# Stick breaking's queries with tokens stationary, in a two-layer decoder trunk on eight cores

## The chip, the cores and the metric

One Trainium2 chip, eight cores, one program. Each core computes the output of its own 128 tokens (OWN) and recomputes what it needs of the earlier ones; no core talks to another. The metric is device time in microseconds of the slowest core, the median of the runs.

Engines: TensorE (PE in the rows; PEld is its weight load), VectorE (DVE), ScalarE (ACT), GpSimd (POOL) and SyncE (SP), whose queue issues nearly all transfers. TensorE's clock is granted at one of two levels, 1.2 and 2.4 GHz; the rows give it as a share of 2.4.

## The reference, cut to what matters

Two layers: native sparse attention, then stick breaking, each followed by a SwiGLU FFN; RMSNorm before each, residual adds, a last RMSNorm. The part that the change touches is stick breaking's projection and scores, for 16 heads of 64:

```python
q, k, v = jnp.split(h @ w_in, 3, axis=-1)          # w_in: 1024 x 3072
q = q * (HEAD_DIM ** -0.5)
z = einsum('bqhd,bhkd->bhqk', q, k)
log_1m_beta = where(before, -softplus(z), 0.0)
suffix = cumsum(log_1m_beta, reverse=True) - log_1m_beta
a = where(before, exp(-softplus(-z) + suffix), 0.0)
mix = einsum('bhqk,bhkd->bqhd', a, v) @ w_out
```

Only the queries of the core's own 128 tokens are needed; keys and values are needed for the last 320 tokens (RECENT), beyond which the weights have vanished. (A flag, computed in the kernel, says whether they have; if not, a slower whole path runs. It doesn't here.)

## The kernel before, in words

All products are in fp32 accuracy by splits: an operand x is written as a high part (a cast to fp32r, on ScalarE) and a low part (x minus high, on VectorE), and three fp32r matmuls high x high, high x low and low x high are added in PSUM.

Activations stand with features on partitions: XH and XL are [128, 8 tiles of 128 features, tokens]. A weight matrix is stored in *strips*: 128 output columns, 8 tiles of 128 input rows, 512 KB. A strip is loaded to W (class `Strips`, line 320, on SP), cast to WHI (line 326, ScalarE), subtracted to WLO (line 331, VectorE), and multiplied (line 144): the strip's tile is stationary, the tokens stream, 320 columns for RECENT, 128 for the own tokens (LAST). W, WHI and WLO have two slots each, so SP waits with the load of strip s for VectorE's split of strip s-2, and ScalarE waits with the cast for TensorE's product of strip s-2.

Stages, in order: sparse attention's front, its attention, the residual projection, `ffn` (its 22 hidden tiles in chunks of 8, 8 and 6; each chunk first multiplies strips of w1 and w3 in turn, then eight strips of w2, of 384 KB in the last chunk), and `recent_stick_and_tail`. Within a stage each engine has a queue of its own, written out by hand in program order; stages are separated by a barrier.

In `recent_stick_and_tail` (from line 3385) a pair j of heads (eight pairs) takes three strips: keys, values, queries, in that order (in the last pair keys, queries, values). Their outputs go round three PSUM banks. Around them, per pair:

- `scores` (lines 3921, 3922): two matmuls a head, the queries q1 against the keys, 320 columns
- `sigmoids` (ScalarE, 3570, 3574): keep = sigmoid(-z), beta = sigmoid(z); GpSimd cuts both at the diagonal (3694)
- `weights` (VectorE, 3753 to 3760): a scan multiplies keep up, then beta times the scan
- `turn` (3937): three transposes of values and of each head's weights, `keep_turned` copies them from PSUM (3743)
- `products` (3949): weights times values; `drain` (3768) writes the mix of the pair

The queries of a pair come out of PSUM with features on partitions: `queries_high` (3561, two ScalarE instructions) and `queries_low` (3728, two on VectorE) split them.

The *tail* is the output projection and the second layer's FFN for the own 128 tokens, with tokens stationary: 74 pieces of weights (512 KB each) come through a ring (3504), are cast and subtracted into six slots (3591, 3781) and stream against 128 tokens in matmuls of 512 columns (3972), two halves, three products each. The ring has PREFETCHED = 15 places: 12 in the unused left half of the columns of H, XH and XL ("lstrided"), three in "lflat". SP issues the first 15 pieces one behind each strip of stick breaking from the third on. The first four pieces are split during the pairs and the first four multiplied around the last pair's products; then `add_h` (3980) adds the residual, and the rest follows.

Of the kernel before, what the change touches and what calls it, by code (L numbers as in the profile page):

```python
# [16 lines left out]
F32 = mybir.dt.float32  # L17
# [511 lines left out]
def ffn(nc, m, tag, span, w1, w3, w2, norm, next_norm):  # L529
# [2852 lines left out]
PREFETCHED = 15  # L3382


def recent_stick_and_tail(nc, m, tag, span, norm, w_in, tail_w, final_gain, out, stored):
# [16 lines left out]
    q1 = put("q1", [P, 2, P], F32R)  # L3402
    at = put("at", [P, 2, nt, P])
    beta = put("beta", [P, 2, nt * P])
# [3 lines left out]
    assert o <= m.big + 6 * t  # L3408
    mix_hi = m.at(f"lmixhi{tag}", m.big + 6 * t, [P, KT, P], F32R)
    mix_lo = m.at(f"lmixlo{tag}", m.big + 7 * t, [P, KT, P], F32R)  # L3410
    splits_at = [m.big + 8 * t, m.big + 10 * t, m.big + 12 * t, m.big + 14 * t, m.st, m.st + 2 * t]
# [6 lines left out]
    strided = m.at(f"lstrided{tag}", m.base, [P, 3 * KT, SEQ])  # L3418
    strided_r = m.at(f"lstridedr{tag}", m.base, [P, 3 * KT, SEQ], F32R)
    flat = m.at(f"lflat{tag}", m.big + 16 * t, [P, 3, 2, HALF])  # L3420
    ring = [strided[:, 2 * i:2 * i + 2, 0:HALF] for i in range(12)] + [flat[:, i] for i in range(3)]
# [10 lines left out]
    def feature_block(first, k0, k1_):  # L3432
# [5 lines left out]
    (k_hi, k_done, k_free, q_hi, q_done, v_done, z_ready, kept_ready, kept_cut, beta_ready, beta_cut, scanned, a_ready, turned,  # L3438
     kept, values, drained, one, ended, counted, flagged, pool_begun) = sems(
        nc, f"s{tag}", "khigh", "kdone", "kfree", "qhigh", "qdone", "vdone", "zready", "keepready", "keepcut", "betaready",  # L3440
# [20 lines left out]
    def strip_out(s):  # L3461

        return m.PS[:, s % 3, :]
# [7 lines left out]
    def turn_psum(j, which):  # L3471
        return m.PS[:, END_BANK_TURN + turn_index(j, which) % 2, 0:nt * P]

# [9 lines left out]
    def strip_index(j, which):  # L3483
        return 3 * j + position(j, which)

    def position(j, which):

        return (0, 2, 1)[which] if j == PAIRS - 1 else which

    def source(j, at_position):  # L3490
        return strip_of(w_in, (1, 2, 0)[position(j, at_position)] * PAIRS + j)
# [8 lines left out]
    with nc.Block() as block:  # L3500
        @block.sync
        def _(sp):
# [3 lines left out]

            for s in range(3 * PAIRS):
# [15 lines left out]
        def _(act):  # L3523
            def split(j, at_position):
                s = 3 * j + at_position
                if j < PAIRS:
                    st.split_high(act, s, s % 2, s // 2 + 1)

            def strip_ready(j, which):
                s = strip_index(j, which)  # L3530
                act.wait_ge(st.multiplied, s + 3)
                return strip_out(s)
# [22 lines left out]
            def queries_high(j):  # L3555
                q = strip_ready(j, 2)
                if j:

                    act.wait_ge(z_ready, 2 * j)
                for h in range(2):  # L3560
                    last = nc.scalar.activation(q1[own(h), h, :], q[own(h), 0:P], ACT.Copy, scale=QSCALE)
                last.then_inc(q_hi, 1)

            def sigmoids(j, h):
# [6 lines left out]
                if i >= 2:  # L3571

                    act.wait_ge(turned, turn_index(j - 1, h + 1) + 1)
                nc.scalar.activation(beta[:, i % 2, 0:n], z_psum(i), ACT.Sigmoid).then_inc(beta_ready, 1)
# [56 lines left out]
            norm.high_parts(act, lambda which: split(0, which))  # L3631
            keys_high(0)
            split(0, 2)
            values_kept(0)
            split(1, 0)
            for j in range(PAIRS - 1):
                last_pair = j == PAIRS - 2
                queries_high(j)
                split(j + 1, 1)
                sigmoids(j, 0)  # L3640
                keys_high(j + 1)
                split(j + 1, 2)
                if last_pair:
                    queries_high(j + 1)
                else:
                    values_kept(j + 1)
                sigmoids(j, 1)
# [7 lines left out]
            sigmoids(j, 1)  # L3655
            mix_high_part(j - 2)
            values_kept(j)
# [32 lines left out]
        def _(pool):  # L3690
# [6 lines left out]
            for i in range(HEADS):  # L3697
# [5 lines left out]
                cut(beta[:, i % 2, 0:P], 0.0, beta_cut)  # L3703

        @block.vector
        def _(dve):
            def split(j, at_position):
                s = 3 * j + at_position
                if j < PAIRS:
                    st.split_low(dve, s, s % 2)  # L3710

            def keys_low(j):
# [4 lines left out]
                z = strip_out(strip_index(j, 0))  # L3717
# [5 lines left out]
            def queries_low(j):  # L3723

                dve.wait_ge(q_hi, j + 1)
                q = strip_out(strip_index(j, 2))
                for h in range(2):
                    last = nc.vector.scalar_tensor_tensor(
                        out=q1[other(h), h, :], in0=q[own(h), 0:P], scalar=QSCALE, in1=q1[own(h), h, :].bitcast(F32),
                        op0=ALU.mult, op1=ALU.subtract)  # L3730
                last.then_inc(q_done, 1)
# [13 lines left out]
            def weights(j, h):  # L3745
# [12 lines left out]
                b = beta[:, i % 2, 0:n]  # L3758
# [66 lines left out]
            norm.scale_and_low_parts(dve, lambda which: split(0, which))  # L3825
# [5 lines left out]
            split(0, 2)  # L3831
            split(1, 0)
            for j in range(PAIRS - 1):
                last_pair = j == PAIRS - 2
                queries_low(j)
                split(j + 1, 1)
# [4 lines left out]
                keys_low(j + 1)  # L3841
                split(j + 1, 2)
# [4 lines left out]
                split(j + 2, 0)  # L3847
                if j >= 2:
                    mix_low_part(j - 2)
                if last_pair:  # L3850
                    weights(j + 1, 0)
                    weights(j + 1, 1)
                keep_turned(j, 2)
                if j >= 3:
                    piece_low(j - 3)
            j = PAIRS - 1
            drain(j - 1)
            mix_low_part(j - 2)
# [42 lines left out]
        def _(pe):  # L3901
            def strip(j, which):
                s = strip_index(j, which)
                if j:

                    kind, pair = (s - 3) % 3, (s - 3) // 3
                    pe.wait_ge((k_done, v_done, q_done)[kind], pair + 1)
                pe.wait_ge(st.low, s + 3)
                strip_products(nc, strip_out(s), m.WHI[:, s % 2], m.WLO[:, s % 2], m.XH, m.XL, KT,
                               LAST if which == 2 else span).then_inc(st.multiplied, 1)  # L3910

            def scores(j, h):
                i = 2 * j + h
                if h == 0:

                    pe.wait_ge(k_done, j + 1)
                    pe.wait_ge(q_done, j + 1)
# [3 lines left out]
                nc.tensor.matmul(z_psum(i), q1[:, h, :], k1[:, j % 2, h, 0:n], start=True, stop=False)  # L3921
# [296 lines left out]
```

## Time and profile before

| | |
|---|---|
| median of 3 runs | 1043.39 us (1041.61 to 1118.88) |
| profiled execution | 1038.87 us, span of its slowest core 1037.2 us |
| spans of the eight cores | 1031.9 to 1037.2 us |
| mean granted clock | 0.952 to 0.959 |
| TensorE busy | 929.9 us, 90% |
| VectorE, ScalarE, GpSimd busy | 64%, 52%, 18% |
| FFN ends, stick breaking begins | about 776 us |
| first strips' products | 785 to 793 us |
| pairs in steady order | 816 to 886 us |
| `add_h`, then the tail | 918 to 1037 us |

Times in the rows are microseconds from the start of the span of core 0, the slowest. The busy time of an engine says what it did, not what set the end; for that there is the chain of waits, which follows the last instruction back, at each step to what released it. The number in brackets at a row of the timeline is the engine's idle time before it and what ended it.

### The profile page before, as it was taken

To read this page: it belongs to the slowest core of one execution; us is meant where nothing else is said; L and a number is where in the kernel's file an instruction comes from. 1 tells how busy PE (TensorE), PEld (TensorE's weight loads), DVE (VectorE), ACT (ScalarE), POOL (GpSimd) and SP (SyncE) were. 2 spreads that over 40 slices of the span, in tenths; PEclk is the share of its full clock that TensorE was granted. 3 is DMA by queue.
4 is the path that set the end of the run, shared out by engine and by line. 5 is a ranking of instruction groups with operands and counts; after the bars stand their busy time and mean duration, and the time that the engine had idled before them with its cause. 6 is when DMAs were issued, how large, how long until landed. Compare 5 with 4: busy or idle time off the path is not lost. (4 is left out here: it accounts for less than half of the span.)

```text
span 1037.2 us, 15193 instructions; the slowest of 8 cores (1031.9 to 1037.2 us)
## 1 busy us (share of the span) xinstructions
PE 929.9 (90%) x5736; PEld 842.8 (81%) x5736; DVE 659.0 (64%) x1013; ACT 544.2 (52%) x920; POOL 183.6 (18%) x215
## 2 busy tenths in 40 slices
PE   4999999967989898996959999999986999889996
PEld 3878888966879787885849999999985998777775
DVE  5653532566979889884554444444455778668885
ACT  7343421445787777873453324333355555557765
POOL 4400000045665756440000000000000000100000
PEclk9999999966999999998969999999996999899998
DMA  8112141310000000002234444444435673349992
GB/s 245 49 58 85 62 129 41 114 26 2 1 8 2 8 1 1 1 2 82 82 101 135 150 150 147 152 144 147 141 79 170 225 220 135 102 152 316 316 314 80
DMA packets 41964, 113.44 MB, mean 109 GB/s; under 512 B 5652, under 2 KB 6200, under 8 KB 41888
## 3 DMA queue, kind: packets, MB, share of 16 engines
q1 hardware_dynamic: 40816, 110.74, 33.5%
q0 software_dynamic: 1072, 1.69, 0.7%
q8 instruction: 47, 0.77, 0.3%
q14 instruction: 29, 0.24, 0.1%
HBM read 111.89 MB, written 0.52 MB: 108 GB/s over the span
## 5 line engine op out<-in xcount | busy, mean ns | idle before, releaser
L144 PE MATMUL PS<-XH,WHI 128*128 128x320 f32 (+3 forms) x872 | 279.9, 339 | 46.2 <-DVE WLO L331 30.4
L144 PE MATMUL PS<-XL,WHI 128*128 128x320 f32 (+3 forms) x872 | 274.4, 333 | 0.0
L144 PE MATMUL PS<-XH,WLO 128*128 128x320 f32 (+3 forms) x872 | 273.9, 332 | 0.0
L326 ACT CAST WHI<-W 128x1024 fp32r<-128x1024 f32 (+1 forms) x129 | 132.7, 1029 | 178.8 <-PE PS L144 149.1
L331 DVE TENSOR_TENSOR WLO<-W,WHI 128x1024 fp32r<-128x1024 f32 (+1 forms) x129 | 156.6, 1214 | 96.8 <-ACT WHI L326 96.4
L144 PEld LDWEIGHTS PS<-XH,WHI 128*128 128x128 f32 (+1 forms) x872 | 168.5, 194 | 60.8 <-issue 24.2
L144 PEld LDWEIGHTS PS<-XL,WHI 128*128 128x128 f32 (+1 forms) x872 | 169.4, 194 | 8.9
L144 PEld LDWEIGHTS PS<-XH,WLO 128*128 128x128 f32 (+1 forms) x872 | 169.2, 194 | 8.8
L2399 ACT CAST rppr<-PS 128x384 fp32r<-128x384 f32 (+2 forms) x160 | 74.6, 485 | 36.5 <-PE PS L2755 34.4
L2622 DVE TENSOR_TENSOR rppr<-PS,rppr 128x384 fp32r<-128x384 f32 (+2 forms) x160 | 84.5, 558 | 13.8 <-ACT rppr L2399 12.9
L2610 DVE TENSOR_REDUCE rnmr<-PS 128x1 f32<-128x640 f32 (+3 forms) x80 | 76.7, 959 | 11.3 <-PE PS L2744 10.3
L3694 POOL TENSOR_SCALAR_AFFINE_SELECT lkeepr<-lkeepr 128x128 f32<-128x128 f32 x16 | 4.7, 295 | 425.0 <-ACT lkeepr L3570 425.0
L2755 PE MATMUL PS<-ident,rtr 128*128 128x128 f32 x388 | 66.7, 283 | 10.8 <-DVE rppr L2622 8.0
L2388 ACT ACTIVATE rtr<-PS,rnmr 128x640 f32<-128x640 f32 (+3 forms) x64 | 58.3, 910 | 18.3 <-DVE rnmr L2610 17.6
L2452 POOL TENSOR_SCALAR rtr<-rtr,rrecr,gates 128x640 f32<-128x640 f32 (+2 forms) x52 | 52.2, 1004 | 63.9 <-DVE rrecr L2615 54.7
L2755 PEld LDWEIGHTS PS<-ident,rtr 128*128 128x128 f32 x388 | 43.9, 144 | 17.1 <-DVE rppr L2622 13.4
L144 PE MATMUL PS<-mhfr,WHI 128*128 128x320 f32 x176 | 54.5, 310 | 0.2 <-DVE WLO L331 0.2
L144 PE MATMUL PS<-mhfr,WLO 128*128 128x320 f32 x176 | 54.4, 309 | 0.0
L144 PE MATMUL PS<-mlfr,WHI 128*128 128x320 f32 x176 | 54.4, 309 | 0.0
L2026 DVE TENSOR_TENSOR proj<-PS,frstdr 128x1024 f32<-128x1024 f32 x12 | 14.6, 1224 | 60.2 <-PE PS L144 56.6
L2816 PE MATMUL PS<-rppr,rvsr 128*128 128x256 f32 x288 | 51.9, 303 | 0.7 <-DVE rppr L2622 0.7
L2737 PE MATMUL PS<-rkar,rqr 128*128 128x384 f32 (+2 forms) x160 | 46.8, 375 | 6.1 <-ACT rkar L2358 3.4
(316 smaller groups left out, 1692.0 us busy)
## 6 DMA issues: line engine op xcount, KB each, us to landing
W<-w SPq DMA_DIRECT2D x60, 512.0 KB, 3.4
lstridedr<-tail_w SPq DMA_DIRECT2D x60, 512.0 KB, 8.7
W<-sb_in SPq DMA_DIRECT2D x24, 512.0 KB, 4.8
W<-nsa_in SPq DMA_DIRECT2D x20, 512.0 KB, 3.6
lflatr<-tail_w SPq DMA_DIRECT2D x14, 512.0 KB, 8.6
H<-x SPq DMA_DIRECT2D x8, 512.0 KB, 11.8
W<-cmp_strips SPq DMA_DIRECT2D x8, 512.0 KB, 3.3
W<-nsa_out SPq DMA_DIRECT2D x8, 512.0 KB, 3.9
```

The costliest lines, as they stand in the source:

```text
L144: last = nc.tensor.matmul(out[:, span.psum(part)], w[:, k, :], x[:, k, part], start=(k == 0 and w is whi and x is xh), stop=(k == n - 1 an ...
L326: self.nc.scalar.copy(self.m.WHI[:, slot, 0:n, 0:cols], self.m.W32[:, slot, 0:n, 0:cols]).then_inc(self.high, 1)
L331: self.nc.vector.tensor_tensor(self.m.WLO[:, slot, 0:n, 0:cols], self.m.W32[:, slot, 0:n, 0:cols], self.m.WHI[:, slot, 0:n, 0:cols].bitcas ...
L2026: nc.vector.tensor_tensor(m.proj[:, job[1], :], psum, rstd[:], ALU.mult).then_inc(st.drained, 1)
L2388: nc.scalar.activation(buf.probs(v)[:, 0:n], score_psum(v), ACT.Exp, bias=buf.nm[:, slot:slot + 1], accum_out=buf.sum[:, slot:slot + 1]).t ...
L2399: nc.scalar.copy(buf.pp[:, p % 2, 0, t0 - a:t1 - a, (v % 2) * P:(v % 2) * P + P], turn_psum(("unit", v, k))[:, 0:(t1 - t0) * P].rearrange( ...
L2452: nc.gpsimd.tensor_scalar(t, t, buf.rec[:, slot:slot + 1], gate, ALU.mult, ALU.mult).then_inc(scaled, 1)
L2610: nc.vector.tensor_reduce(buf.nm[:, slot:slot + 1], score_psum(v), AX.X, ALU.max, negate=True).then_inc(maxed, 1)
L2622: nc.vector.tensor_tensor(buf.pp[:, p % 2, 1, t0 - a:t1 - a, cols], turn_psum(("unit", v, k))[:, 0:(t1 - t0) * P].rearrange("p (t n) -> p ...
L2737: nc.tensor.matmul(out[:, c0:c1], first, buf.ka[:, b, a * P + c0:a * P + c1], start=True, stop=False)
L2755: last = nc.tensor.transpose(turn_psum(key)[:, (t - t0) * P:(t - t0 + 1) * P], buf.probs(v)[:, (t - a) * P:(t - a + 1) * P], m.ident[:])
L2816: last = nc.tensor.matmul(out, lhs, rhs, start=start, stop=(closes and n == len(todo) - 1))
```

## The change

Four things.

1. *Queries.* The eight query strips are replaced by one product with the tokens stationary and the weights streaming. The weights come in a new layout, eight tiles of 128 input rows by all 1024 query columns (`sb_queries`), 512 KB each. For each tile k: six matmuls of 512 columns, into two PSUM banks over all k. ScalarE scales both halves to SBUF (`queries_kept`), TensorE transposes them in eight blocks (`turn_queries`), ScalarE and VectorE split them for all pairs at once (`queries_high`, `queries_low`). The splits of the tiles use the same two WHI/WLO slots as the strips.
2. *Their loads.* The eight query tiles go to the first eight places of the tail's ring. SP issues them in `ffn`, in the last chunk, behind the loads of w1's and w3's strips and ahead of those of w2, without a wait.
3. *The ring.* 13 places instead of 15; SP issues the pieces behind strips from pair 2 on, the thirteenth behind the last strip.
4. *The pairs.* Two strips a pair. Both splits of the coming strips stand ahead of the pair's sigmoids and scans on ScalarE and VectorE; both heads' scores are computed together; a third buffer of beta; copies of the turned weights move to the next pair's start. In the last but one iteration pieces 0 and 1 are multiplied before the last strip, behind waits for the values of the pair and the keys of the next; pieces 2 and 3 stand between the last products.

```diff
-def ffn(nc, m, tag, span, w1, w3, w2, norm, next_norm):
+def ffn(nc, m, tag, span, w1, w3, w2, norm, next_norm, loads_too=None):
...
                         st.load(sp, 2 * i + slot + s0, slot, strip_of(w, i + f0))
+                if s0 and f0 + nf == FT and loads_too:
+                    loads_too(sp)
                 for i in range(0, KT // 2):
...
-PREFETCHED = 15
+PREFETCHED = 13
...
+    def is_query(s):
+        return 2 <= s < 2 + KT
...
             for s in range(3 * PAIRS):
-                st.load(sp, s, s % 2, source(*divmod(s, 3)))
-                if 2 <= s < 2 + PREFETCHED:
-                    piece(s - 2)
+                if is_query(s):
+                    continue
+                st.load(sp, s if s < 2 or s >= 4 + KT else s - KT, s % 2, source(s))
+                if s >= 4 + KT:
+                    piece(pieces)
+                    pieces += 1
+            for i in range(pieces, PREFETCHED):
+                piece(i)
...
+            def split(s):
+                if is_query(s):
+                    act.wait_ge(q_loaded, 16 * KT)
+                    act.wait_ge(st.multiplied, s + 1)
+                    nc.scalar.copy(whole(m.WHI, s % 2), ring[s - 2]).then_inc(st.high, 1)
+                elif s < 3 * PAIRS:
+                    st.split_high(act, s, s % 2, (s if s < 2 else s - KT) // 2 + 1)
...
+            def queries_kept():
+                act.wait_ge(st.multiplied, 2 + KT + 2)
+                for half in range(2):
+                    nc.scalar.activation(q_tok[:, half, :], query_psum(half), ACT.Copy, scale=QSCALE).then_inc(q_kept, 1)
+
+            def queries_high():
+                for half in range(2):
+                    act.wait_ge(q_turned, half + 1)
+                    for h in range(2):
+                        last = nc.scalar.copy(q1[own(h), h, 4 * half:4 * half + 4, :],
+                                              query_turned_psum(half)[own(h)].rearrange("p (j n) -> p j n", n=P))
+                    last.then_inc(q_hi, 1)
...
             keys_high(0)
-            split(0, 2)
+            split(2)
             values_kept(0)
-            split(1, 0)
+            for s in range(3, 2 + KT):
+                split(s)
+            split(strip_index(1, 0))
+            queries_kept()
+            queries_high()
             for j in range(PAIRS - 1):
-                last_pair = j == PAIRS - 2
-                queries_high(j)
-                split(j + 1, 1)
+                if j:
+                    values_kept(j)
+                split(strip_index(j + 1, 1))
+                split(strip_index(j + 2, 0))
                 sigmoids(j, 0)
+                sigmoids(j, 1)
                 keys_high(j + 1)
...
             for j in range(PAIRS - 1):
                 last_pair = j == PAIRS - 2
-                queries_low(j)
-                split(j + 1, 1)
+                if j:
+                    keep_turned(j - 1, 1)
+                    keep_turned(j - 1, 2)
+                split(strip_index(j + 1, 1))
+                split(strip_index(j + 2, 0))
                 if j:
                     drain(j - 1)
                 keep_turned(j, 0)
                 weights(j, 0)
-                keys_low(j + 1)
-                split(j + 1, 2)
-                keep_turned(j, 1)
                 if last_pair:
-                    queries_low(j + 1)
+                    keys_low(j + 1)
                 weights(j, 1)
-                split(j + 2, 0)
+                if not last_pair:
+                    keys_low(j + 1)
...
+            def queries():
+                for k in range(KT):
+                    pe.wait_ge(st.low, 2 + k + 3)
+                    for n_, (x, w) in enumerate(((m.XH, m.WHI), (m.XH, m.WLO), (m.XL, m.WHI))):
+                        for half in range(2):
+                            last = nc.tensor.matmul(query_psum(half), x[:, k, LAST.all],
+                                                    w[:, k % 2, 4 * half:4 * half + 4, :].rearrange("p k n -> p (k n)"),
+                                                    start=(k == 0 and n_ == 0), stop=(k == KT - 1 and n_ == 2))
+                    last.then_inc(st.multiplied, 1)
...
-            strip(0, 2)
+            queries()
             for j in range(PAIRS - 1):
-                last_pair = j == PAIRS - 2
                 strip(j + 1, 0)
-                if j:
+                if not j:
+                    turn_queries()
+                else:
+                    products(j - 1, 0)
                     products(j - 1, 1)
                 scores(j, 0)
+                scores(j, 1)
                 turn(j, 0)
-                strip(j + 1, 2 if last_pair else 1)
-                scores(j, 1)
-                turn(j, 1)
-                if last_pair:
-                    products(j, 0)
+                if j == PAIRS - 2:
+
+                    pe.wait_ge(v_done, j + 1)
+                    pe.wait_ge(k_done, j + 2)
+                    for i in range(2):
+                        piece_products(i).then_inc(taken, 1)
+                    turn(j, 1)
                     scores(j + 1, 0)
                     scores(j + 1, 1)
                     strip(j + 1, 1)
+                    turn(j, 2)
                 else:
-                    strip(j + 1, 2)
-                    products(j, 0)
-                turn(j, 2)
+                    strip(j + 1, 1)
+                    turn(j, 1)
+                    turn(j, 2)
...
+    def load_queries(sp):
+        for k in range(KT):
+            sp.dma_start(ring[k], sb_queries[k].rearrange("p (a n) -> p a n", a=2)).then_inc(q_loaded, 16)
```

## Rows read from the trace of the kernel before

**Rows 1.** Stretches: us; busy us (instructions) of PE, PEld, DVE, ACT, POOL; PEclk; DMA share; GB/s.

```profile
740.00:750.00 10.00, 10.00 (x70) 9.91 (x69) 4.80 (x6) 2.79 (x5) 0.00 (x0) 1.00 0.47 135
...
785.50:797.00 11.50, 7.88 (x45) 7.56 (x45) 8.45 (x20) 6.66 (x13) 0.00 (x0) 0.91 0.50 182
797.00:807.00 10.00, 9.83 (x50) 9.64 (x50) 3.14 (x5) 2.97 (x5) 0.00 (x0) 0.66 0.81 239
...
821.00:835.00 14.00, 14.00 (x98) 12.65 (x98) 10.15 (x19) 6.99 (x14) 1.13 (x4) 1.00 0.75 214
...
891.00:905.40 14.40, 13.20 (x69) 11.11 (x69) 9.21 (x19) 6.92 (x16) 1.98 (x7) 0.76 0.16 63
...
943.00:1037.00 94.00, 82.96 (x384) 65.66 (x382) 74.40 (x72) 61.42 (x74) 0.00 (x0) 0.96 0.79 256
```

**Rows 2.** The chain of waits: start us, us, what; pairs 1 and 6, then the tail.

```profile
816.28 3.52 PE PS L144 x24
819.80 0.80 PE PS L3949 x6
820.60 0.34 PE PS L3921
...
821.28 0.48 PE PS L3937 x3
...
826.25 2.73 PE PS L144 x24
...
886.17 3.52 PE PS L144 x24
...
920.29 5.47 PE PS L3972 x24
```

**Rows 3.** Timeline of PE: start us, us, line, operation, tiles; idle before.

```profile
797.17 0.33 PE L144 MATMUL PS<-XH,WHI 128*128 128x128 f32 x1 [3.73 <-DVE WLO L331]
...
802.34 0.47 PE L144 MATMUL PS<-XH,WLO 128*128 128x320 f32 x1
...
804.21 0.47 PE L144 MATMUL PS<-XH,WHI 128*128 128x320 f32 x1
...
918.34 1.95 PE L3980 MATMUL PS<-ident,H 128*128 128x128 f32 x16
```

**Rows 4.** Costliest groups, the splits of weights; then one ScalarE instruction of the timeline.

```profile
L326 ACT CAST WHI<-W 128x1024 fp32r<-128x1024 f32 (+1 forms) x129 | 132.7, 1029 | 178.8 <-PE PS L144 149.1
L331 DVE TENSOR_TENSOR WLO<-W,WHI 128x1024 fp32r<-128x1024 f32 (+1 forms) x129 | 156.6, 1214 | 96.8 <-ACT WHI L326 96.4
...
958.13 0.59 ACT L3627 CAST lstridedrr<-PS 128x512 fp32r<-128x512 f32 x1 [1.54 <-PE PS L3995]
```

**Rows 5.** Timelines of SP, ACT, DVE and PE at the FFN's first w2 strip.

```profile
738.54 24.91 SPq L320 DMA_DIRECT2D W<-w  x9
...
746.31 0.83 ACT L326 CAST WHI<-W 128x768 fp32r<-128x768 f32 x1
...
747.16 0.96 DVE L331 TENSOR_TENSOR WLO<-W,WHI 128x768 fp32r<-128x768 f32 x1 [1.52 <-ACT WHI L326]
...
749.39 0.31 PE L144 MATMUL PS<-mhfr,WHI 128*128 128x320 f32 x1
```

**Rows 6.** DMA issues (at 738, 0 to 30, 798, tail: KB, us to landing); two stretches.

```profile
W<-w SPq DMA_DIRECT2D x1, 512.0 KB, 3.2
...
place<-place SPq DMA_DIRECT2D x1, 8.0 KB, 13.2
...
W<-sb_in SPq DMA_DIRECT2D x1, 512.0 KB, 8.1
...
lstridedr<-tail_w SPq DMA_DIRECT2D x23, 512.0 KB, 12.8
...
8.00:12.00 4.00, 0.00 (x1) 0.03 (x1) 2.51 (x2) 3.11 (x4) 0.00 (x0) 1.00 0.98 296
...
788.00:790.00 2.00, 2.00 (x16) 2.00 (x15) 1.93 (x5) 0.93 (x3) 0.00 (x0) 1.00 1.06 419
```

More of the change, by code:

```diff
@@ L3381, with end_ring, recent_stick_and_tail @@
 END_BANK_Z, END_BANK_TURN, END_BANK_VALUES = 3, 5, 7
-PREFETCHED = 15
-def recent_stick_and_tail(nc, m, tag, span, norm, w_in, tail_w, final_gain, out, stored):
+PREFETCHED = 13
+def end_ring(m, tag):
+    t = SEQ * 4
+    strided = m.at(f"lstrided{tag}", m.base, [P, 3 * KT, SEQ])
+    flat = m.at(f"lflat{tag}", m.big + 18 * t, [P, 1, 2, HALF])
+    return strided, [strided[:, 2 * i:2 * i + 2, 0:HALF] for i in range(12)] + [flat[:, 0]]
+def recent_stick_and_tail(nc, m, tag, span, norm, w_in, tail_w, final_gain, out, stored, strided, ring, q_loaded):
     t = SEQ * 4
@@ L3401, in recent_stick_and_tail @@
     keep = put("keep", [P, 2, n])
-    q1 = put("q1", [P, 2, P], F32R)
     at = put("at", [P, 2, nt, P])
-    beta = put("beta", [P, 2, nt * P])
+    beta = put("beta", [P, 3, nt * P])
     prod = put("prod", [P, n + 8])
@@ L3459, in other, with strip_out, query_psum, query_turned_psum @@
         return slice(HD - HD * h, 2 * HD - HD * h)
-    def strip_out(s):
-        return m.PS[:, s % 3, :]
+    def strip_out(j, which):
+        return m.PS[:, (2 * j + which + 2) % 3, :]
+    def query_psum(half):
+        return m.PS[:, END_BANK_Z + half, :]
+    def query_turned_psum(half):
+        return m.PS[:, END_BANK_TURN + half, :]
     def z_psum(i):
@@ L3472, in turn_psum, with beta_of @@
         return m.PS[:, END_BANK_TURN + turn_index(j, which) % 2, 0:nt * P]
+    def beta_of(i):
+        return beta[:, i % 3, :]
     def gate_psum(c):
@@ L3702, in _, with split @@
                 pool.wait_ge(beta_ready, i + 1)
-                cut(beta[:, i % 2, 0:P], 0.0, beta_cut)
+                cut(beta_of(i)[:, 0:P], 0.0, beta_cut)
         @block.vector
         def _(dve):
-            def split(j, at_position):
-                s = 3 * j + at_position
-                if j < PAIRS:
+            def split(s):
+                if is_query(s):
+                    dve.wait_ge(st.high, s + 1)
+                    nc.vector.tensor_tensor(whole(m.WLO, s % 2), ring[s - 2], whole(m.WHI, s % 2).bitcast(F32),
+                                            ALU.subtract).then_inc(st.low, 1)
+                elif s < 3 * PAIRS:
                     st.split_low(dve, s, s % 2)
@@ L3721, in keys_low, with queries_low @@
                 last.then_inc(k_done, 1)
[L3723 to L3731, printed above, removed]
+            def queries_low():
+                for half in range(2):
+                    dve.wait_ge(q_hi, half + 1)
+                    for h in range(2):
+                        q = query_turned_psum(half)[own(h)].rearrange("p (j n) -> p j n", n=P)
+                        last = nc.vector.tensor_tensor(q1[other(h), h, 4 * half:4 * half + 4, :], q,
+                                                       q1[own(h), h, 4 * half:4 * half + 4, :].bitcast(F32), ALU.subtract)
+                    last.then_inc(q_done, 1)
             def keep_turned(j, which):
@@ L3830, in _ @@
             keys_low(0)
-            split(0, 2)
-            split(1, 0)
+            for s in range(2, 2 + KT):
+                split(s)
+            split(strip_index(1, 0))
+            queries_low()
             for j in range(PAIRS - 1):
                 last_pair = j == PAIRS - 2
-                queries_low(j)
-                split(j + 1, 1)
+                if j:
[3 more added lines that the diff above has]
+                split(strip_index(j + 2, 0))
                 if j:
@@ L3856, in _ @@
             j = PAIRS - 1
+            keep_turned(j - 1, 1)
+            weights(j, 0)
+            weights(j, 1)
+            keep_turned(j - 1, 2)
+            mix_low_part(j - 2)
             drain(j - 1)
-            mix_low_part(j - 2)
             for which in range(3):
@@ L3916, in scores @@
                     pe.wait_ge(k_done, j + 1)
[L3917 removed]
+                    pe.wait_ge(q_done, j // 4 + 1)
                 if i >= 2:
                     pe.wait_ge(beta_ready, i - 1)
[L3921 to L3922 removed]
+                nc.tensor.matmul(z_psum(i), q1[:, h, j, :], k1[:, j % 2, h, 0:n], start=True, stop=False)
+                nc.tensor.matmul(z_psum(i), q1[own(h), h, j, :], klo[own(h), j % 2, 0:n], start=False,
                                  stop=True).then_inc(z_ready, 1)
@@ L3934, in turn @@
                     pe.wait_ge(kept, turn_index(j, which) - 1)
-                src = vfeat[:] if which == 0 else beta[:, which - 1, :]
+                else:
+                    pe.wait_ge(q_done, 2)
+                src = vfeat[:] if which == 0 else beta_of(2 * j + which - 1)
                 for c in range(nt):
@@ L4031, in _ @@
                 turn(j, which)
-            for i in range(2):
-                piece_products(i).then_inc(taken, 1)
+            piece_products(3).then_inc(taken, 1)
             products(j, 0)
-            piece_products(2).then_inc(taken, 1)
             products(j, 1)
-            piece_products(3).then_inc(taken, 1)
             add_h()
```

111 lines of the change are left out of this document (51 added, 60 removed).

## The prediction

> **What bounds the kernel now.** I read the table of stretches first [rows 1]. At the end of the FFN (740 to 750) TensorE is busy all 10.00 us. In one pair of the stick-breaking stage (821 to 835) it is busy 14.00 of 14.00 us, VectorE 10.15, ScalarE 6.99. At the stage's ends it waits: 7.88 busy of 11.50 us before 797, and 13.20 of 14.40 at the last pair, where the granted clock is 0.76. In the tail it is busy 83 of 94 us and the DMA engines 0.79. So until 891 only TensorE's own work counts, and a transfer counts as soon as TensorE must wait for it.
>
> The chain of waits [rows 2] then gives the pair: its strips of keys start at 816.28 and at 886.17, five pairs apart, so a pair takes 69.89 / 5 = 13.98 us, all of it TensorE: two strips of 3.52, the query strip of 2.73, two products of 0.80, four score matmuls of up to 0.34, three turns of 0.48. The query strip has 24 matmuls of 128 columns in 2.73 us, 0.114 each; a matmul of 512 columns goes every 5.47 / 24 = 0.228 us. Queries with tokens stationary are 48 of those.
>
> **Removed and added on TensorE, at full clock.** Eight query strips go: 8 x 2.73 = 21.8 us. Added: 48 x 0.228 = 10.9 and eight transposes of 128 columns at 0.48 / 3 = 0.16, 1.3 together. Net 9.6 us less. The section "Back-to-back issue gap" of the Trainium skill's page "TensorE: Matmul & The Clock Gate" gives about 131 ns for sustained matmuls of 512 columns; by it the 48 would cost 6.3 us, not 10.9. The row decides, and is 0.228.
>
> Casts and subtractions of weights stay at 24 each, of 1.03 and 1.21 us [rows 4]; they only move: eight now stand together at the stage's start. ScalarE's and VectorE's 16 small query instructions each become 6 and 4 of up to 512 columns; nearest row: 0.59 us for a cast of 512 columns from PSUM [rows 4]. I take 0.60 and 0.69. The third beta buffer costs a memset of a few tens of ns before TensorE needs VectorE. The pieces' transfers come later and the ring is 13 deep instead of 15: 13 pieces are at least 13 x 6 x 0.228 = 17.8 us of TensorE ahead, and the slow loads of the tail land in 12.8 us [rows 6]. I cost it at nothing; were that cover gone, TensorE would wait in the tail for casts that wait for transfers.
>
> **The head, walked.** Strips 0 and 1 are unchanged and TensorE starts the first query product at 797.17 [rows 3], as now. It has waited over 3 us by then, and its clock falls: in 797 to 807 it is 0.66 [rows 1], so 3.4 us of that stretch's work are lost. At the low level 320 columns go every (804.21 - 802.34) / 7 = 0.267 us [rows 3], so 512 take 0.43 and a query tile 2.56 instead of 1.37 us. There are two split buffers, so the cast of tile k waits for product k-2: cast 1.03, subtraction 1.21 and some 0.3 of handing over, 2.5 us in all, cover only 1.37 of product k-1 at full clock. Tiles 0 to 2 at the low clock run back to back to 804.1; tile 3 ends at 805.7; then about 1.0 us is lost before tiles 4, 6 and strip (1,0). Tile 7 ends at 813.3, strip (1,0) at 817.9, the transposes at 819.2. Then ScalarE (2 x 0.60) and VectorE (2 x 0.69) make the first half ready at 821.3 and the second at 822.7; two scores run between, the turn waits for the second; VectorE is then behind with the split of strip (1,1), and TensorE runs it from 823.9 to 827.5. The second turn waits 0.7 for VectorE's scan. Strip (2,0) starts at 829.2, where it starts at 816.03 now: 13.2 us later, with six more queries done.
>
> **Pairs 1 to 5.** TensorE 13.98 - 2.73 = 11.25 us. VectorE, whose busy time of a pair is 10.15 now and loses a subtraction and the query's small ones, but gains a piece's in pairs 3 to 6: two subtractions 2.3, three copies 1.5, two scans with their product 3.1, keys 1.0, drain 0.6, piece 1.15, small 0.2: 9.9 us. In order: the split of strip (j+2,0) ends at 5.9 us of the pair, the weights at 9.0 and 10.5, and the turns want them at 10.6 and 11.0. It fits, by 0.5 us. Strip (7,0) starts at 829.2 + 56.2 = 885.4, against 885.9 now.
>
> **The last pair.** Pieces 0 and 1 now stand behind the keys of pair 7, whose ScalarE and VectorE parts follow both sigmoid pairs and a scan. TensorE is done at 7.1 us of the pair and waits to 10.3: 3.2 us, and the clock falls again as it does there now (0.76 over 14.4 us, [rows 1]): twelve matmuls and the scores cost 7.5 us instead of 4.1. From there to the adding of h: strip 3.6, turn 0.5, products and pieces 2 and 3 with the turns, and 0.6 of waiting for the drain: it begins 30.1 us after strip (7,0), at 915.5, against 918.34 now [rows 3]. **The stage wins 2.8 us**, not 9.6: its ends eat the rest.
>
> **The loads in the FFN.** Eight transfers of 512 KB (4.19 MB) are put on SP's queue between the last strip of w3 and the first of w2, with no wait ahead of them. That last strip is issued at 738.54 [rows 5] and lands 3.2 us later [rows 6], at 741.7. The first w2 strip (384 KB) is behind them, and behind it everything else on SP. ScalarE casts it at 746.31, VectorE's part ends at 748.1, TensorE starts on it at 749.39 [rows 5]; so it may land 1.3 us late for nothing. How does a transfer fare behind a burst? At the kernel's start the 8 KB of `place` need 13.2 us [rows 6]: they come behind the eight 512 KB of x. So the queue is served in order. The rate of such a burst on all cores was 296 GB/s (8 to 12 us), the best two microseconds of the stick stage 419 [rows 6]. I take 320, near the burst: 4.19 / 0.32 = 13.1 us, and 1.2 for the strip, lands at 756.0; cast 0.83, subtraction 0.96, handing over 0.1: TensorE starts at 757.9, **8.5 us late**. After such a wait the clock falls, as after 3.7 us at 797: 3.3 us more. The strips behind land in time, and TensorE is full to the FFN's end, so nothing gives it back. Sum 11.8 us. At 419 GB/s it is 5.1 + 3.3 = 8.4.
>
> The page "DMA: Bandwidth & Descriptors" of the Trainium skill, section "Queues, rings and completion order", says that each engine consumes the descriptors of a queue in ring order. By that rule alone the burst could not be overtaken at all; the trace's 13.2 us agree.
>
> **Sum.** +11.8 - 2.8 = +9.0 us. The profiled execution took 1038.87 us (span 1037.2 and 1.7 around it), so 1047.9; the median is 1043.39, 4.5 above, so **1052**. About 2% (20.9 us) is what a measurement of this kernel can tell from no change: I forecast within it, on the slow side.
>
> **Rivals.**
> - *The burst is hidden.* Were the w2 strip served beside it, or its lateness covered, only -2.8 is left: 1040.6. For: DMA share is under 0.5 in the FFN. Against: `place`, and TensorE's cover of 1.3 us. 12%.
> - *Slower by over 2%: the burst is slow.* Place: the same wait. A load of sb_in behind a piece and two others (2.1 MB in 10.6 us) took 8.1 us [rows 6], 197 GB/s. At that rate the strip lands at 765.0, TensorE is 17.5 late: +18.0, 1061. Past +20.9 it goes below 175 GB/s. 8%, over 2% slower 5%.
> - *The clock stays low through the queries.* With 1 us of waiting in 4 it may not come back before 817: 20.5 us for eight tiles instead of 16.1, +4.4: 1057. Against: the tail has 11 us of waits in 94 and is granted 0.96 [rows 1]. 12%.
> - *The pair is not shortened as said.* If the vector chain misses its 0.5 us each pair (a split that waits for the cast of strip (j+2,0)), 1.4 us in five pairs: +7, 1059. That is the case of a reordering that only puts another engine in TensorE's place. 9%.
> - *A gain of over 2%* needs more than all 21.8 us of the queries; 1%.
>
> **Numbers.** The forecast (stall between the two rates: 1049 to 1054) has 58%. The range takes in the hidden burst below and most of the slow cases: 1040 to 1061. Faster 0.01, same 0.93, slower 0.06.
>
> **What would show it.** In the FFN's last chunk: a wait of TensorE of 5 to 9 us before the first w2 strip, ScalarE's cast there released by a DMA, PEclk 0.5 behind it. In the head: query tiles in twos with 1 us between, strip (2,0) 13 us after now relative to the stage's start. In the middle: pairs of 11.2 us, all TensorE. In the last pair: 3 us waiting for keys. The forecast is wrong if TensorE shows no gap at 750, or if pairs stay above 12 us.

## The result and the profile after

The changed kernel took 1054.45 us in the median of its four runs, the kernel before 1043.07 beside it: ratio 1.0103, 95% interval 1.0065 to 1.0141, so 7 to 15 us slower. Medians here and below are of all runs, but ratios leave out those in which the cores of a die fell into a second, slower state; without these the two kernels took 1053.21 (1051.09 to 1055.68) and 1042.75, which is 10.5 us apart. The prediction said 1052, range 1040 to 1061; the median of 1054.45 lies in the range, and just outside the band of 1049 to 1054 that had 58%.

The profiled execution is core 1's, the slowest. First the table of stretches of the kernel after, with the columns of [rows 1]:

```profile
740.00:750.00 10.00, 9.26 (x63) 8.94 (x62) 4.76 (x7) 4.31 (x6) 0.00 (x0) 1.00 0.65 196
750.00:760.00 10.00, 4.82 (x33) 4.55 (x32) 0.50 (x1) 0.44 (x1) 0.00 (x0) 0.88 1.02 363
760.00:770.00 10.00, 5.90 (x29) 5.93 (x30) 3.72 (x6) 3.23 (x5) 0.00 (x0) 0.61 0.40 124
...
870.00:880.00 10.00, 10.00 (x67) 9.00 (x66) 7.41 (x14) 5.73 (x12) 1.12 (x4) 1.00 0.58 184
...
910.00:920.00 10.00, 7.42 (x22) 5.56 (x23) 5.82 (x13) 3.66 (x10) 0.75 (x4) 0.66 0.17 54
```

Where TensorE was busy 10.00 of 10 us at the end of the FFN [rows 1], it is now busy 4.82 and 5.90, with the DMA engines at 1.02 and then a granted clock of 0.61. Who waited there (the waits of that stretch, summed; TensorE's timeline; ScalarE's timeline; SP's timeline):

```profile
ACT WHI L326 <- DMA W<-w: 11.8, 2, 10.4
PE PS L144 <- issue: 9.3, 1, 9.3
...
747.54 0.38 PE L144 MATMUL PS<-XH,WHI 128*128 128x320 f32 x1 [0.74 <-DVE WLO L331]
...
764.10 0.60 PE L144 MATMUL PS<-mhfr,WHI 128*128 128x320 f32 x1 [9.29 <-issue]
...
762.18 0.83 ACT L326 CAST WHI<-W 128x768 fp32r<-128x768 f32 x1 [10.41 <-DMA W<-w]
...
743.30 6.39 SPq L4180 DMA_DIRECT2D lstridedr<-sb_queries  x8
749.74 29.79 SPq L320 DMA_DIRECT2D W<-w  x8
```

ScalarE waits 10.4 us for the first w2 strip, which SP could issue only at 749.74, behind the eight query tiles, and which then comes behind their bytes: on all eight cores it landed 0.9 to 1.7 us after the last of the tiles. The late issue alone would have cost nothing. In the kernel before, such a strip lands 3.1 us after its issue; here that would have been 752.8, and the cast and the subtraction of [rows 5] would have had it ready by 754.8, when TensorE came for it. TensorE stands for 9.29 us before it multiplies that strip; its row says "issue", as the profile found no releaser, but the cast that it depends on began at 762.18. In [rows 5] the same cast and the same matmul follow without a gap. The strips just ahead of the burst land later too: the last w3 strip, issued at 742.93, took 5.0 us instead of 3.2, and the one before it, issued at 738.80, took 6.3, so that TensorE waited 0.74 us at 747.54, as it does on no core of the kernel before. What slows that one, issued 4.5 us ahead of this core's burst, no run shows.

The chain of waits after, through the head, one pair, and the last pair (columns as in [rows 2]):

```profile
801.16 8.74 PE PS L144 x45
...
813.61 5.50 PE PS L3954 x12
819.18 1.06 ACT WHI L3555
820.26 1.24 DVE WLO L3742
821.54 1.67 PE PS L3954 x6
...
838.89 0.69 DVE lq1r L3763
839.61 1.24 DVE WLO L331
840.98 6.15 PE PS L144 x24
847.13 0.66 PE PS L3994 x6
847.79 3.52 PE PS L144 x24
...
858.77 3.52 PE PS L144 x24
...
902.72 3.52 PE PS L144 x24
906.24 1.45 PE PS L4006 x12
...
909.53 3.04 issue
912.58 5.46 PE PS L4029 x12
```

In the head the chain leaves TensorE for ScalarE and VectorE between query tiles, and once more for the splits of the turned queries; the strip behind them takes 6.15 us instead of 3.52, at the low clock (0.56 from 841 to 847). From 847.79 the pairs are TensorE alone, 10.99 us each (858.77 - 847.79, and 902.72 - 847.79 over five) against 13.98 [rows 2]. At the last pair TensorE waits 3.04 us, and the twelve matmuls of pieces 0 and 1 take 5.46 us, where they took 2.76 before.

Read core by core, because the two profiles have different slowest cores (means of eight cores, us):

| | before | after |
|---|---|---|
| TensorE's last product ahead of the first w2 strip ends at | 748.7 (744.3 to 750.9) | 749.9 (743.7 to 755.5) |
| its idle time there | 0 | 9.0 (7.5 to 10.8) |
| from the start on that strip to stick breaking's first load | 27.1 | 28.9 |
| from that load to the adding of h | 140.5 (138.1 to 142.0) | 137.7 (136.8 to 138.8) |
| from there to the end | 119.0 | 120.1 |

So 9.0 + 1.8 - 2.8 + 1.2 = 9.2 us, and with an arrival 1.1 us later 10.3; the mean of the eight spans grew by 10.4 (1035.2 to 1045.6). The two slowest cores are further apart, 14.3 us (1051.5 against 1037.2), because the slowest of after came to that place 5.3 us later than the slowest of before. Of these, 4.4 were there when it issued the last w3 strip (742.93 against 738.54 [rows 5]), ahead of every changed instruction. Why the cores arrive so unevenly is not settled; the spread between cores is 6 to 12 us in the runs below too.

### The profile page after: what moved, and what is told of

It is laid out like the page before. It is cut to its first block and busy times, and to the rows that moved or that the text cites. A ratio compares the mean times of both kernels' runs of the same rounds, so it can differ in the third digit from the quotient of the medians.

```text
span 1051.5 us, 14886 instructions; the slowest of 8 cores (1038.0 to 1051.5 us)
## 1 busy us (share of the span) xinstructions
PE 930.1 (88%) x5600; PEld 837.8 (80%) x5600; DVE 654.0 (62%) x1001; ACT 543.5 (52%) x910; POOL 184.8 (18%) x215
## 5 line engine op out<-in xcount | busy, mean ns | idle before, releaser
L144 PE MATMUL PS<-XH,WHI 128*128 128x320 f32 (+2 forms) x808 | 261.4, 343 | 42.2 <-DVE WLO L331 27.2
L144 PE MATMUL PS<-XL,WHI 128*128 128x320 f32 (+2 forms) x808 | 256.1, 336 | 0.0
L144 PE MATMUL PS<-XH,WLO 128*128 128x320 f32 (+2 forms) x808 | 255.9, 336 | 0.0
L326 ACT CAST WHI<-W 128x1024 fp32r<-128x1024 f32 (+2 forms) x121 | 124.3, 1028 | 206.1 <-PE PS L144 156.1
L331 DVE TENSOR_TENSOR WLO<-W,WHI 128x1024 fp32r<-128x1024 f32 (+2 forms) x121 | 146.7, 1213 | 117.0 <-ACT WHI L326 116.9
L144 PEld LDWEIGHTS PS<-XH,WHI 128*128 128x128 f32 (+1 forms) x808 | 156.0, 194 | 57.0 <-issue 25.9
L144 PEld LDWEIGHTS PS<-XL,WHI 128*128 128x128 f32 (+1 forms) x808 | 156.6, 194 | 8.8
L144 PEld LDWEIGHTS PS<-XH,WLO 128*128 128x128 f32 (+1 forms) x808 | 156.2, 193 | 8.8
L2612 DVE TENSOR_REDUCE rnmr<-PS 128x1 f32<-128x640 f32 (+3 forms) x80 | 76.7, 959 | 11.3 <-PE PS L2746 10.4
L2757 PE MATMUL PS<-ident,rtr 128*128 128x128 f32 x388 | 66.8, 283 | 10.5 <-DVE rppr L2624 8.0
```

The costliest lines, as they stand in the source:

```text
L144: last = nc.tensor.matmul(out[:, span.psum(part)], w[:, k, :], x[:, k, part], start=(k == 0 and w is whi and x is xh), stop=(k == n - 1 an ...
L326: self.nc.scalar.copy(self.m.WHI[:, slot, 0:n, 0:cols], self.m.W32[:, slot, 0:n, 0:cols]).then_inc(self.high, 1)
L331: self.nc.vector.tensor_tensor(self.m.WLO[:, slot, 0:n, 0:cols], self.m.W32[:, slot, 0:n, 0:cols], self.m.WHI[:, slot, 0:n, 0:cols].bitcas ...
L2612: nc.vector.tensor_reduce(buf.nm[:, slot:slot + 1], score_psum(v), AX.X, ALU.max, negate=True).then_inc(maxed, 1)
L2757: last = nc.tensor.transpose(turn_psum(key)[:, (t - t0) * P:(t - t0 + 1) * P], buf.probs(v)[:, (t - a) * P:(t - a + 1) * P], m.ident[:])
```

## The experiments

Theory: the change costs its place in SP's queue. What the stage wins and loses is a matter of its own. Rivals: the bytes cost wherever they stand; the loss is the stage's; the loss is upstream.

**The query tiles spread over the FFN's middle chunk.**

```diff
                     for slot, w in ((0, w1), (1, w3)):
                         st.load(sp, 2 * i + slot + s0, slot, strip_of(w, i + f0))
-                if s0 and f0 + nf == FT and loads_too:
-                    loads_too(sp)
+                    if loads_too and f0 == FFN_CHUNKS[0]:
+                        loads_too(sp, i)
...
```

> The changed kernel with its eight query tiles loaded one at a time, behind each pair of strips of the FFN's middle chunk, instead of as a burst in the last chunk. Theory (the burst blocks SP's queue): TensorE's wait of 8 to 11 us at the first w2 strip is gone on every core, and so is the low clock behind it; stick breaking starts at 771 to 778 us on all cores as in the kernel before; the time is 1043.1 - 3.4 (the stage's gain, read from after against before) + 1.2 (the tail's loss) = 1041. Rival 1 (4.19 MB more in the FFN cost the same wherever they stand): 1052 to 1055, the waits only spread over the middle chunk. Rival 2 (the loss is in the stages ahead of the FFN, where the slowest core arrived 5 us later in the profile of after): the FFN still starts late on some cores, 1045 to 1048.

Measured 1042.01 us, ratio to before 0.999 (0.9963 to 1.0017). TensorE never waits at the w2 strip on any core; from there to stick breaking's first load it is 27.0 to 27.8 us. The table of stretches of this run, core 1:

```profile
740.00:750.00 10.00, 10.00 (x70) 9.91 (x69) 5.32 (x7) 4.19 (x6) 0.00 (x0) 1.00 0.45 141
750.00:760.00 10.00, 9.84 (x65) 9.29 (x64) 5.12 (x9) 4.02 (x7) 0.00 (x0) 1.00 0.46 120
760.00:770.00 10.00, 10.00 (x69) 10.00 (x69) 6.38 (x11) 6.06 (x11) 0.00 (x0) 1.00 0.52 145
```

The same bytes in the same stage cost nothing, one at a time. TensorE's last product ahead of the w2 strip ended between 744.6 and 754.1, nearly as unevenly as in the profile of after and 0.6 us later in the mean, yet the time is that of before: the uneven arrival is not what made the change slow, and rival 2 falls with rival 1. It also shows what the rest of the change is worth: the stage takes 137.1 us on the mean of the cores, 3.5 less than before, the tail 1.2 more, and the time shows no gain, as its interval holds 1.

**The burst alone, in the kernel before.** Its first eight tail pieces are loaded where the change loads the query tiles:

```diff
+                if s0 and f0 + nf == FT and loads_too:
+                    loads_too(sp)
...
-                if 2 <= s < 2 + PREFETCHED:
+                if 2 + KT <= s < 2 + PREFETCHED:
                     piece(s - 2)
```

> The kernel before with one thing of the change: the first eight pieces of the tail are loaded as a burst in the FFN's last chunk, where the change loads its query tiles, instead of behind stick breaking's strips. Theory: a wait of 8 to 11 us at the first w2 strip and about 2 us of low clock, nothing won elsewhere: 1043 + 11 = 1054. Rival (the burst is harmless, and what is slower comes from the stage's new order and its head): 1043, no wait at 749 us.

Measured 1055.29 us, ratio 1.0122 (1.0097 to 1.0146). TensorE waits 9.0 to 11.0 us (mean 10.1) at the first w2 strip, on all eight cores; the stage (140.4) and the tail (118.9) are those of before. The burst alone makes the whole loss, and somewhat more, as here no shorter stage makes up for part of it.

**Half the burst.** Tiles 0 to 3 spread, 4 to 7 at the burst's place.

```diff
+                    if loads_too and f0 == FFN_CHUNKS[0] and i < 4:
+                        loads_too(sp, (i,))
                 if s0 and f0 + nf == FT and loads_too:
-                    loads_too(sp)
+                    loads_too(sp, range(4, KT))
...
```

> The changed kernel with half the burst: query tiles 0 to 3 spread over the middle chunk, 4 to 7 as a burst in the last. Theory (the w2 strip waits for the bytes ahead of it at some 300 GB/s, and TensorE has 3 us of cover): landing 6.5 us earlier than with the full burst, a wait of 2 to 3 us, clock hardly falls: 1043 to 1045. Rival (a fixed cost of the burst: its issue on SP, 6.4 us for eight, or a stall of the queue): half the issue time, but a wait of 5 us or more: 1046 to 1049.

Measured 1046.76 us (1.0053, 1.0032 to 1.0073), above both the 1043 to 1045 of the theory and, just, inside the rival's band. The waits are 2.4 to 4.7 us, mean 3.8, so the rival's 5 us or more did not come, against 9.0 for twice the bytes (10.1 in the run with the burst alone). The difference is 2.5 to 3.0 us for each MB, so 330 to 400 GB/s. That the wait more than doubles with the bytes fits a cover that is used up first: in the kernel before, the strip lies ready 1.5 to 1.7 us ahead of its cast on the eight cores, not the 3 us that I had expected. Two sizes do not show that the wait is a straight line. I had also expected the clock to hold after a wait of 3 us, but the way to the stage's first load (28.7 us) is still 1.6 us longer than before.

**The whole burst, behind the last w2 strip.**

```diff
-                if s0 and f0 + nf == FT and loads_too:
-                    loads_too(sp)
                 for i in range(0, KT // 2):
                     for slot in range(2):
                         st.load(sp, 2 * i + slot + s0 + 2 * nf, slot, strip_of(w2, 2 * i + slot, nf, f0), nf)
+                if s0 and f0 + nf == FT and loads_too:
+                    loads_too(sp)
```

> The changed kernel with its whole burst of eight, at the same rate and in the same chunk, but issued behind the last w2 strip instead of ahead of the first. Theory (the place in SP's queue costs, not the bytes): no wait of TensorE at the first w2 strip; the burst lands at about 777 us, and the stage's first strip, issued at 776, comes 0 to 2 us later than now: 1042 to 1044. Rival (4.19 MB in a burst late in the FFN cost anyway, through the loads of stick breaking's first strips or through contention between cores): 1047 or more.

Measured 1042.96 us (1.0007, 0.997 to 1.0045). The waits at the w2 strip are gone. The burst's end still touches the next stage, as the chain of this run shows on core 4:

```profile
778.63 6.28 DMA W<-sb_in
```

That load takes 4.87 us in the chain of the kernel before. On the mean of the cores, TensorE's first product stands 8.7 us behind that load's issue, against 6.7 with the tiles spread, the upper end of the 0 to 2 expected, and the whole stage is 2.6 us longer (139.6 against 137.1). The same bytes, from the first issue to the last landing in 17.5 us against 16.7, but some 24 us later on the queue: by the two ratios to before, about 10 us less.

**The head: five places for the query tiles' splits.** On top of the spread loads.

```diff
+    def query_split(k, low=False):
+
+        place = k % 5
+        if place < 3:
+            return (wlo if low else whi)[place][:]
+        return whole(m.WLO if low else m.WHI, place - 3)
...
-                    act.wait_ge(st.multiplied, s + 1)
-                    nc.scalar.copy(whole(m.WHI, s % 2), ring[s - 2]).then_inc(st.high, 1)
+                    if s >= 2 + 3:
+                        act.wait_ge(st.multiplied, s - 2)
+                    nc.scalar.copy(query_split(s - 2), ring[s - 2]).then_inc(st.high, 1)
...
-            keys_high(0)
             split(2)
+            split(3)
+            keys_high(0)
```

> As e1_spread, and the query tiles' splits go round five places instead of two (three of them free places of the tail's splits), the first two split ahead of pair 0's keys. Theory (the head is slow because the split of tile k waits for the product of tile k-2, and because TensorE waits 3.6 us ahead of tile 0): TensorE has no wait ahead of the queries, the eight tiles take 11 us at full clock instead of 17.8, strip (2,0) starts 36 to 38 us after the stage's first product instead of 46.6: 9 us less than e1_spread, 1032. Rival (VectorE's splits of 1.2 us each and the clock bound the queries whatever the places): 16 us or more from the first to the last query product, at most 3 us less than e1_spread.

Measured 1033.24 us, ratio 0.9925 (0.9906 to 0.9945), 8.8 less than with the spread alone. The stage is 129.3 us instead of 137.1 on the mean of the cores. In the chain (core 5) only one wait is left inside the queries, where none was expected:

```profile
787.64 8.74 PE PS L144 x42
...
798.47 1.07 ACT lwhi2r L3563
799.56 1.24 DVE lwlo2r L3751
800.84 7.11 PE PS L3966 x30
```

Five tiles run in 7.11 us, 1.42 each, and strip (2,0) starts 38.4 us after the stage's first product (826.02 - 787.64) instead of 46.6, a little more than the 36 to 38 expected. The rival's 16 us for the tiles did not come: all eight take 12.6.

**The last pair: keys first.** On top of the spread loads; the same on VectorE.

```diff
                 split(strip_index(j + 2, 0))
+                if j == PAIRS - 2:
+                    keys_high(j + 1)
                 sigmoids(j, 0)
                 sigmoids(j, 1)
-                keys_high(j + 1)
+                if j < PAIRS - 2:
+                    keys_high(j + 1)
```

> As e1_spread, and in the last but one iteration ScalarE's and VectorE's work on the keys of the last pair stands ahead of the sigmoids and scans of pair 6. Theory (TensorE's 3.0 us of waiting ahead of pieces 0 and 1, and the low clock behind it, come from that order): no wait there, the twelve matmuls of the pieces take 2.8 us instead of 5.5, and from strip (7,0) to the adding of h it is 24 us instead of 28.7; 4 to 5 us less than e1_spread, 1037. Rival (the wait only moves: the scans come 2.7 us later, and TensorE waits for the turns of pair 6 instead): at most 1 us less, 1041 to 1042.

Measured 1036.59 us, ratio 0.9945 (0.9915 to 0.9976), by the two ratios 4.7 less than the spread alone. The chain (core 7), at the place where after has 3.04 and 5.46:

```profile
891.43 3.52 PE PS L144 x24
894.95 1.45 PE PS L4009 x12
...
897.77 0.48 PE PS L3997 x3
898.25 2.75 PE PS L4032 x12
```

No wait, and the pieces at full clock. From strip (7,0) to the adding of h it is 23.0 us (914.39 - 891.43) instead of 28.7, and the stage is 132.0 us, 5.0 less than with the spread alone. The rival's wait for the turns of pair 6 did not come: no gap of TensorE over 0.6 us is left there.

**The tail, first attempt.** The split of piece 4 ahead of the last pair's sigmoids (ScalarE) and scans (VectorE), on top of the spread loads.

```diff
             j = PAIRS - 1
+            piece_high(4)
             sigmoids(j, 0)
             sigmoids(j, 1)
             values_kept(j)
             mix_high_part(j - 2)
-            piece_high(4)
```

> As e1_spread, and the split of piece 4 stands ahead of the last pair's sigmoids on ScalarE and ahead of its scans on VectorE, where both engines wait for TensorE. Theory (the tail is 1.2 us longer than before, on every core, because VectorE comes late to pieces 5 to 7): from the adding of h to the end of the span 118.9 us as in the kernel before instead of 120.1. Rival (the ring of 13 instead of 15 makes the tail longer): still 120.1. The time itself moves by 1 us at most: 1041.

Measured 1042.22 us (0.9985, 0.9943 to 1.0026), and the tail stays at 120.1, as the rival said: the theory missed. That the ring is not the reason either comes out below. The chain of this run (core 3) says why piece 4 did not help:

```profile
917.65 0.28 DVE own_mix L3802
917.97 1.23 DVE lwlo5r L3815
...
919.40 1.14 DVE lwlo0r L3815
920.53 1.15 DVE lwlo1r L3815
921.72 3.72 PE PS L4029 x15
```

Piece 4 isn't on it. Three subtractions are, for pieces 5, 6 and 7, and they stand in VectorE's order behind the drain of pair 7 (own_mix), so they can't begin before the last product.

**All together.** The spread, the five places, keys first, piece 4.

> e4_slots with the order of e5_keys and that of e8_piece4. If the three waits (head, last pair, tail's first pieces) are independent, the gains add: 1033.2 - 4.5 - 1.2 = 1027 to 1028. If a wait removed in the head only moves into the last pair, 1031 or more.

Measured 1027.92 us, ratio 0.9856 (0.9784 to 0.9927), in the 1027 to 1028 expected. The gains add: the stage takes 124.6 us, where 137.1 less the 7.8 of the five places and the 5.0 of the keys is 124.3. The tail stays at 120.2, so piece 4 adds nothing here either.

**The tail, second attempt.** As the last, with VectorE's order changed:

```diff
             mix_low_part(j - 1)
-            drain(j)
             piece_low(5)
+            piece_low(6)
+            drain(j)
             mix_low_part(j)
```

> As e6_all, and VectorE subtracts pieces 5 and 6 ahead of the drain of pair 7, not behind it. Theory (what makes the tail 1.2 us longer is the run of three subtractions behind the drain, which now begins right at the adding of h because the last products were moved behind piece 3): piece 7 is ready 1.2 to 2 us sooner after the adding of h, the tail takes 118.6 to 119.0 us on all cores instead of 120.1 to 120.2, as in the kernel before, and the time is 1026.5 to 1027. Rival (the ring of 13 or the transfers set it): the tail stays at 120.1.

Measured 1028.18 us, ratio 0.987 (0.9843 to 0.9898), above the 1026.5 to 1027 expected, but the time can't show less than 1 us. The tail is 119.2 to 119.8 us on the eight cores, mean 119.5, against 120.2 in the run before it and 119.0 in the kernel before: 0.8 of these 1.3 us come back, and the 118.6 to 119.0 expected is missed. In the chain of core 5 the subtractions are gone:

```profile
906.85 1.98 PE PS L4052 x16
908.84 5.47 PE PS L4044 x24
```

So that order was the larger part of the tail's loss. Where the loss sits can be read core by core. TensorE's wait for the split of y, its longest in the tail (1.4 us), ends 10.3 us after the adding of h before, 11.1 after and 10.5 here. From that wait to the last product it is 99.2 to 99.4 us on every core, before and after, and a block of the tail takes 17.79 us after (987.75 - 969.96 in its chain) and 17.76 before: TensorE lost nothing to the ring of 13. The rest, 0.4 us, comes behind the last product (9.4 us to the end before, 9.7 after and here); what makes it stays open.

## Why the prediction held, and where it missed

**The loads in the FFN.** Held. Forecast a wait of 8.5 us and 3.3 of low clock, 11.8; measured 9.0 and 1.8, 10.8. The mechanism was read from one row, the 13.2 us of an 8 KB transfer behind eight large ones [rows 6], and from TensorE's full busy time behind it; the runs with the burst alone, halved and moved confirm each part. The wait came a little longer, the clock cost half of what I took from the stick stage's head. The section "Queues, rings and completion order" of the Trainium skill's page "DMA: Bandwidth & Descriptors" says that each engine consumes a queue's descriptors in ring order. The traces agree: the strip landed behind the last query tile on all eight cores.

**The rate.** I took 320 GB/s near [rows 6]'s 296. The burst moved at 363 in 750 to 760, and the two burst sizes give 330 to 400. A term sized too low, whose effect did not show in the wait: the landing of the strip, 18.2 us after the issue of the last w3 strip on the mean of the cores, was 0.7 later than my 17.5. SP took 6.39 us to issue the eight, where I had them in the queue at once; that this slow start ate what the rate gave is only argued.

**The head.** The mechanism was right, the size 3.0 us short on the profiled core: strip (2,0) starts 46.6 us after the stage's first product, where I walked to 43.6. The first tile began 0.8 us later than walked, and the tiles took 17.8 us (813.61 to 831.43), not 16.1. A query matmul at full clock was sized well: 0.237 us in the run with five places (7.11 / 30), against 0.228. Half of the 3.0 us is the choice of cores, as on the mean of the eight strip (2,0) starts 14.7 us later than before, against the 13.2 forecast. One step failed that the sum does not show, the one behind the transposes: I had TensorE at full clock again from 823.9, but it had just waited 2.3 us, and the clock was 0.56 from 841 to 847, so strip (1,1) took 6.15 us instead of 3.6. Strip (1,0) and the transposes were walked 1.4 us too long and the wait for the second turn 1.0, which nearly makes up for it. I counted two falls of the clock behind the stage's first strips where there are three.

**The pairs.** 10.99 us against 11.25, TensorE alone: right, and 0.26 too careful each, 1.3 us in five.

**The last pair.** The wait was 3.04 us (forecast 3.2), the pieces at low clock 5.46. From strip (7,0) to the adding of h 28.7 us (931.43 - 902.72) against 30.1.

**The stage's sum.** -2.8 forecast, -2.8 on the mean of the cores. That the two agree to the tenth is luck: the head's 3.0 too little and the 1.3 and 1.4 too much behind it nearly cancel, and the stage of the kernel before took from 138.1 to 142.0 us on its cores, where I worked from the core with 142.0.

**The tail.** Missed: costed at nothing, it is 1.2 us longer. I priced only the ring, which does cost nothing, and did not follow VectorE's queue. Before, piece 3 stood between the last products and the adding of h, and covered the drain; now the products are last, so the drain and three subtractions start later against TensorE. That is 0.8 us of the loss; 0.4 comes behind the last product and is not explained.

**The sum.** +9.0 forecast, +9.2 by the phases, +10.4 by the mean of the spans, and 11.4 between the medians of all runs. The two largest terms are right in mechanism, but the clock's 1.5 us too much and the tail's 1.2 too little nearly cancel, which is luck. The rival "the burst is hidden" is refuted by the waits on all eight cores, "the pair is not shortened" by 10.99 us, the slow burst by its rate; the low clock through all queries did not come, as tiles 2 to 7 ran at full clock.

## What to carry to other kernels

Before transfers without a wait are put into a queue, look at what is issued next behind them, how many bytes that makes it wait for, and how long its reader is covered; here 4 MB in front of a strip with 1.7 us of cover cost 11 us in wait and clock, and the same 4 MB one at a time, or behind the last strip, cost nothing or little. Moving work together saves TensorE its instructions but takes away what covered their splits: give such a block its own places, and put at the front of each queue what TensorE asks for first. When the order of TensorE's last products is changed, follow VectorE's queue behind them too.

## What the runs showed of the hardware that I had not expected

What a wait of TensorE cost in clock did not grow with the wait. The 2.34 us behind the transposes are followed by a granted clock of 0.56 for six microseconds, and strip (1,1) took 2.6 us longer than at full clock (6.15 against 3.52). The waits of 9.0 us at the w2 strip cost 1.8 us in clock on the mean of the cores, and those of 3.8 us with half the burst 1.6. The three waits of 0.9 us between query tiles left the clock at 1.00 (819 to 831). The eight cores reach the last w2 strips of the FFN 6 to 12 us apart, differently in each profile, though they run the same program.
